# A decoder layer on 8 cores: accumulation groups that are woven between attention batches are kept in one piece

**Profile.** The page is one execution under the profiler, slowest core; times in us unless marked ns, Lnnn a source line. Parts: engine busy times, 40 slices in busy tenths (PEclk is TensorE's granted clock), DMA queues, the critical chain, the costliest instruction groups (busy, mean ns, idle before and its releaser), DMA issues.

```text
span 2725.5 us, 57187 instructions; the slowest of 8 cores (2700.8 to 2725.5 us)
## 1 busy us (share of the span) xinstructions
PE 2453.3 (90%) x20700; PEld 1363.9 (50%) x20700; DVE 1321.1 (48%) x2673; ACT 1316.0 (48%) x1454; POOL 522.0 (19%) x392
## 2 busy tenths in 40 slices
PE   2877898889888699999999999999989999999896
PEld 1334454445455355555555555555545555555443
DVE  4266584665655533544444444443434344344564
ACT  0323445455455366555556555555555555565010
POOL 0021120220221212005002300500230050014044
PEclk9898899999999899999999999999999999999998
DMA  8956777758534735445635644564454436355352
GB/s 217 270 133 170 167 173 184 209 161 209 160 112 142 246 127 164 160 150 164 213 134 163 216 169 140 166 212 145 153 187 163 168 118 224 123 185 183 122 186 85
DMA packets 179928, 461.79 MB, mean 169 GB/s; under 512 B 17478, under 2 KB 55110, under 8 KB 159948
## 3 DMA queue, kind: packets, MB, share of 16 engines
q1 hardware_dynamic: 103052, 303.44, 33.8%
q10 hardware_dynamic: 73728, 135.30, 16.5%
q0 software_dynamic: 2880, 19.40, 4.7%
HBM read 431.20 MB, written 65.67 MB: 182 GB/s over the span
## 4 chain that ended last, share of the span: by engine, by line
PE 73%; DVE 8%; DMA 8%; issue 4%; ACT 3%; SPq 2%; POOL 1%; ACTq 1%; DVEq 0%; POOLq 0%
PE pst L843 21%; PE pst L725 17%; PE pst L854 10%; PE pst L707 10%; PE pst L824 3%; DMA Kr<-KTs 2%; PE pst L776 2%; PE pst L783 2%; PE pst L804 2%; PE pst L790 2%; PE pst L797 2%; ACT PT L899 2%; DMA R<-w_in 1%; DMA QT<-Qs 1%; PE pst L831 1%
## 5 line engine op out<-in xcount | busy, mean ns | idle before, releaser
L899 ACT ACTIVATE PT<-pst 128x1024 bf16<-128x1024 f32 x992 | 961.0, 1022 | 713.0 <-PE pst L707 711.3
L843 PE MATMUL pst<-R 128*128 128x512 bf16 x2816 | 653.4, 381 | 15.7 <-DVE R L1176 10.3
L725 PE MATMUL pst<-Vr,PT 128*128 128x129 bf16 x8832 | 616.1, 223 | 10.8 <-DMA Vr<-Vs 8.2
L725 PEld LDWEIGHTS pst<-Vr,PT 128*128 128x128 bf16 x8832 | 515.0, 99 | 136.5 <-issue 136.3
L707 PE MATMUL pst<-QT,Kr 64*128 64x256 bf16 x4480 | 367.7, 277 | 52.4 <-DMA QT<-Qs 20.7
L843 PEld LDWEIGHTS pst<-R 128*128 128x128 bf16 x2816 | 265.3, 98 | 297.4 <-issue 27.0
L854 PE MATMUL pst<-R 128*128 128x512 bf16 x1408 | 321.8, 379 | 3.3 <-DVE R L1176 2.4
L707 PEld LDWEIGHTS pst<-QT,Kr 64*128 64x128 bf16 x4480 | 169.4, 95 | 297.1 <-issue 274.8
L1168 DVE SCALAR_TENSOR_TENSOR R<-R,pst 128x512 f32<-128x512 f32 x176 | 120.8, 686 | 323.6 <-ACT R L953 322.9
L1236 POOL TENSOR_TENSOR small<-small 128x2 f32<-128x2 f32 x64 | 47.4, 741 | 1059.7 <-DVE small L1112 1059.7
L953 ACT ACTIVATE R<-pst 128x512 f32<-128x512 f32 x176 | 105.1, 597 | 240.5 <-PE pst L843 232.9
(11 more groups left out here) (108 smaller groups left out, 2077.3 us busy)
## 6 DMA issues: line engine op xcount, KB each, us to landing
Vr<-Vs ACTq DMA_DIRECT2D x256, 260.0 KB, 4.8
Kr<-KTs ACTq DMA_DIRECT2D x256, 256.0 KB, 4.3
R<-wg_b SPq DMA_DIRECT2D x40, 1024.0 KB, 6.4
R<-wu_b SPq DMA_DIRECT2D x40, 1024.0 KB, 7.2
R<-xT SPq DMA_DIRECT2D x128, 256.0 KB, 10.8
R<-wd_b SPq DMA_DIRECT2D x32, 1024.0 KB, 6.7
R<-w_ada SPq DMA_DIRECT2D x48, 512.0 KB, 7.0
R<-wo_b SPq DMA_DIRECT2D x16, 1024.0 KB, 6.9
```

Of the source, the lines that this page charges most:

```text
L725: ins = e.matmul(out=Oacc(m, tb), lhsT=PT[n % 2][:, pair, m, t, tb * 128:(tb + 1) * 128], rhs=Vr[r][:, (i + 2 * pair + t) % 8, 0:129], sta ...
L843: ins = e.matmul(out=bk, lhsT=tile_of(wk, j, fg)[:, kc, fl * 128:(fl + 1) * 128], rhs=hT2[:, kc, :], start=(kc == 0), stop=(kc == 7))
L899: e.activation(out=dst, in_=src, func=AF.Exp, scale=0.125).then_inc(p_rdy, 1)
```

**Old kernel.**

| | us |
|---|---|
| median of 3 runs | 2738.06 (2730.11 to 2777.83) |
| the profiled execution | 2727.05 |
| span of its slowest core (core 5) | 2725.5 |
| TensorE matmuls busy | 2453.3 (90%) |
| VectorE busy | 1321.1 (48%) |
| ScalarE busy | 1316.0 (48%) |
| score matmuls idle until an exponential (lines 899, 897) | 17.6 and 5.2 |

**Computes.**

```python
# BATCH 4, SEQ 8192, D_MODEL 1024, 4 heads of 2 maps x 64, values 128 wide, D_FF 2816
h = modulate(x, sh1, sc1)
q, k, v_a, z = jnp.split(h @ w_in[l], [D_ATTN, 2 * D_ATTN, 3 * D_ATTN], axis=-1)
...
# causal differential attention, per head:
sc = jnp.einsum('bqhmd,bkhmd->bhmqk', q_blk, k) * scale
p = jax.nn.softmax(jnp.where(mask, sc, -jnp.inf), axis=-1)
w = p[:, :, 0] - lam * p[:, :, 1]
a = jnp.einsum('bhqk,bkhe->bqhe', w, v)
a = rms_norm(a, subln_g[l]) * (1.0 - lam_init)
...
u, vs = jnp.split(jax.nn.gelu(z), 2, axis=-1)
g_out = spatial_gating(u, vs, ...)
mixed = jnp.concatenate([a, g_out], axis=-1) @ w_out[l]
x = layer_norm(DEEPNORM_ALPHA * x + (1.0 + g1)[:, None, :] * mixed, ...)
h = modulate(x, sh2, sc2)
f = (jax.nn.silu(h @ w_gate[l]) * (h @ w_up[l])) @ w_down[l]
x = layer_norm(DEEPNORM_ALPHA * x + (1.0 + g2)[:, None, :] * f, ...)
```

**Change tried.** The loop that hands out fill goes on, beyond what is due, as long as the next step is the second half of a group of 8 or one of the later parts of a down projection. A batch thus never stands between the matmuls of one group. When a group may begin is decided as before: by the cost of its first half or part alone. The matmuls, their number and the order of the fill among itself stay the same, as do buffers and waits.

```diff
@@ -204,7 +204,8 @@
         due = total * (k + 1) / len(units)
         if unit[-1][0] == "ep1":
             due += 8
-        while at < len(fill) and (given + cost(fill[at]) <= due or cost(fill[at]) == 0 or k == len(units) - 1):
+        while at < len(fill) and (given + cost(fill[at]) <= due or cost(fill[at]) == 0 or k == len(units) - 1
+                                  or fill[at][0] in HALVES and fill[at][-1] == 1 or fill[at][0] in ("d1", "d2")):
             given += cost(fill[at])
             out.append(fill[at])
             at += 1
```

**Outcome.** New time over old: 1.0036, so close to no change.

The change makes the kernel a little slower: 2744.27 us median against 2738.55 us (20 runs each), a ratio of 1.0036 (95% interval 1.0020 to 1.0052), about 10 us. The forecast was 2793 us, in a range from 2766 to 2814 us.

The account below looks back on a forecast made before the run. TensorE's matmuls were taken as the path, with exponentials hidden only under fill. Down projections +43 us, groups of 8 +9 and +15 us (a third absorbed) made +62, less slack +55: 2793 us, 8 in 10 between 2766 and 2814.

Parts of the forecast that it names:

- The price of an empty batch: Batch without fill behind it: exponentials no longer hidden, 2.36 us in place of 1.47, costing 0.89 us less about 0.1.
- Where the empty batches fall: From 960 us on, 48 whole down-projection groups of 22 matmuls leave about 60 batches empty, 12 second ones: +43 us.
- A second empty batch in a row: Second batch running without fill: 1.94 us against 1.47, so about 0.5 us.
- The step that failed: Groups of 8 whole: some 11 more empty batches from 960 us, +9 us; 19 earlier, +15 us, a third absorbed.
- earlier freed accumulators: Strongest way to the other side: with fewer switches they give 10 us, empty-batch waits replace existing ones; time 2725 us.

Follow-up runs that it names:

- Two more kernels: Against the kernel before: only the down projections kept whole (ratio 1.0106); fill held back behind every second batch during down projections, groups still split (ratio 1.0132).

**Why the forecast was wrong.**

**The outcome and its cause.** Fill is the projection matmuls that are handed out between the batches of attention; a batch without any behind it is called empty. The change is two changes of opposite sign, and the time is the difference. Keeping the down projections, 22 matmuls each, whole costs 29 us: alone it gave 1.0106 of the time before. It leaves batches empty, and behind such a batch TensorE waits for exponentials. Keeping the groups of eight matmuls whole gains 18 us: alone it gave 0.9933. Together they make the +10 us (1.0036) that was measured. The forecast had the first effect and took the second for a loss.

**The price of an empty batch was right.** It was put at 0.89 us less 0.1 us for a saved switch between fill and batch. In the kernel after, a full batch without fill, alone, costs 0.80 us above an ordinary one (median of 26 cases). That exponentials are the reason was shown by halving them: then an empty batch cost 0.00 us, and the same change gained about 20 us in place of losing 10. The 0.1 us came out right for another reason than was given: no switch is saved, but a batch without fill and without a wait takes 1.56 us and not the 1.47 us that the price was reckoned from.

**Where the empty batches fall was right in kind, too high in size.** The forecast took 60 empty batches, few of them there already, and +43 us for the down projections. There were 49 more and +27.8 us in the stretch concerned, +29 us in all: 0.57 us for each in place of 0.72. Two sorts are cheaper than the full batch that stood for all. A second empty batch in a row adds 0.3 us, not the 0.5 us that was assumed. Batches next to the diagonal, with one pair of tiles or with mask matmuls, cost a median of 0.37 us.

**The step that failed: groups of eight were counted as a loss of 19 us (9 us behind 960 us and 10 us before it, after a third of 15 was taken off), and gained 18 us.** These 37 us are most of the error of some 45 us. First, few batches became empty by them: 3 behind batch 148 where 11 were expected, as most batches behind the end of a head's half were empty or nearly empty already; and 10 before it. Those 10 show no cost: the stretch from batch 6 to 148 took 646.2 us in place of 647.3. Two more kernels with the list of before in this stretch took 650.5 and 654.5 us, so that a cost of a few us can't be told, but the 10 us of the forecast aren't there. The likely reason, seen in the traces and not tried, is that TensorE waits there anyway (79 to 83 us of idle time, for VectorE, GpSimd and loads) and the waits changed their names: for exponentials 7.0 to 12.7 us, for the evictions of key groups 8.4 to 0 us. Second, a whole group moves the point at which the next group begins. With halves, the next group often began directly behind a second half; with whole groups a batch mostly stands between them. Between the end of a group in a bank and the start of a gate or up group in the same bank two batches lie in 164 of 308 cases, before in 77. That gives a late eviction a further 1.57 us. The waits of gate and up matmuls for VectorE fell by it from 14.7 to 6.1 us in the stretch from batch 148 to 574, which became 11.3 us shorter. The forecast named "earlier freed accumulators" only as the way to the other side and gave them no time in its sum.

**Why evictions were late.** The profile before had shown it: gate matmuls idle for VectorE's line 1176, 10.3 us in only 6 waits, up to 4.8 us long. Few long waits point to a collision and not to a steady shortage. While GpSimd scales and shifts a finished row (2.35 us), VectorE's operations on two tensors in SBUF take up to 2.6 us in place of 0.42 us (2.38 us where one begins 0.25 us behind GpSimd's), and the evictions queue behind them. With GpSimd's work cut to an eighth, these waits fell from 14.7 to 2.4 us, and whole groups of eight were worth 2.4 us in batches 148 to 574 in place of 11.3 us. The longest of these waits, 4.77 us near 2220 us on every core, costs more than itself: behind it TensorE ran at a granted clock of 0.50 for 3.4 to 6.8 us, which didn't happen with GpSimd's work cut. The eviction itself, with one operand in PSUM, kept its 0.69 us. The Trainium skill, page "GPSIMD Engine Reference", section "1. Specifications", says that GpSimd shares its SBUF interfaces with VectorE and contends with VectorE's instructions that have two SBUF inputs or run in a two-port mode; the trace agrees, with 2.38 us against 0.42 us for the one kind and an unchanged 0.69 us for the other.

**What stays open.** Of the 18 us by time (14 us in the profiled spans), 11.3 us lie in batches 148 to 574, and 8.9 of these go with the evictions that GpSimd's work makes late. With that work cut, keeping the groups of eight whole still gained 10.7 us in the whole kernel (2695.17 to 2684.49 us, one run each): about 3 us before batch 6, 4 us up to batch 148, 2.4 us behind it and 1 us at the end. About half of the gain thus has other causes, which no run tried; in the traces they are waits that moved. The kernel with GpSimd's work cut was 18 us shorter in batches 148 to 574, more than the 12.3 us that gate and up matmuls waited less. The traces account for the rest: all of TensorE's idle time there fell from 78.1 to 63.2 us, and the time at half clock from 47.4 to 38.1 us, which by an estimate is another 4.6 us.

**What to carry to other kernels.**

Where one engine's work is woven between pieces that hide another's latency, count for each rule the slots that are left empty: here a lump of 22 matmuls every second batch cost 29 us though no work was added, and rounding at 8 left 13 more batches empty and still gained 18 us. Before pricing such a rule, look also at what else the order sets, above all how far the end of one use of a bank is from its next use, and whether rare long waits (10.3 us in 6 waits) could be hidden by it. Reckon such a price from a batch that waits for nothing: its length without fill is 1.56 us here, not the 1.47 us from its first matmul to the first of the fill. Of a change that does two things, try each alone: one half of this one makes the kernel 0.7% faster, the other 1.1% slower.

**What the runs showed of the hardware that was not expected.**

- A running GpSimd tensor operation (128x1024 f32, 2.35 us) stretches VectorE operations with both inputs in SBUF from 0.42 to 2.38 us, so that they end 0.28 us behind it; operations with an operand in PSUM kept 0.69 us (some 400 cases on the eight cores). Two tensor inputs aren't needed for it: under such a GpSimd operation a TENSOR_SCALAR of 128x1024 f32 in SBUF took 2.65 us in place of 0.81, one of 128x2 took 2.07 in place of 0.17. Cutting it shortened 1646.5 us of TensorE-bound work to 1628.4 us, although neither engine is busy half of the time.
- A wait can cost more than its length: behind 4.77 us of waiting, TensorE's granted clock fell to 0.50 for 3.4 to 6.8 us on all eight cores, and four matmuls took 1.86 us in place of 1.03.
- TensorE's recorded idle time understates a stall: a batch pair with 0.52 us of recorded waiting took 0.80 us more than two ordinary ones. The distance between the starts of the same step is the safer measure.
